# Opening of a three-layer kernel: the first shift and scale by feature tiles on VectorE, in place of two whole rows on TensorE

### What does this kernel compute?

```python
mod = silu(c) @ ada_w[0] + ada_b[0]            # 6 x 1024: the first two rows are shift and scale
h = x * (1 + scale) + shift                    # 256 x 1024
mq, mk, mv, gq, gk, gv, gg, glr = split(h @ w_in)   # 512,512,512,256,256,512,512,16 columns
log_gate = log_sigmoid(glr @ gk_w2 + gk_b) / 16
# chunked gated linear attention of gq, gk, gv; softmax attention of mq, mk, mv; output projection
```

### What was edited?

The weights of shift and scale are stored anew as eight pieces of 1 MB, one for each feature tile, with 128 columns of shift and 128 of scale. VectorE sums each piece over eight steps of 256 columns. TensorE turns the sum into two columns of PSUM (a sum over partitions), ScalarE adds the bias and makes that tile of `h`. Units 6, 7, 8 and 9 are kept open in four PSUM banks and take each tile of `h` as it comes; the low-rank unit, padded to 32 columns and spread over four column groups of the array, follows in the last tile. The loads of units 6 to 9 stand between the pieces in the queue. Behind the opening the order of the layer is set anew: `consts` comes after unit 10 instead of after unit 6, the modulation sums stand at other places, and the first modulation row after these two is loaded once piece 7 has landed.

```diff
 
         def ada_at(n, q):
-            if n < 2:
-                return S(4 * n + q, 2048)
...
+        def first_at(j):
+
+            return S(j, 8, 256)
+
         def start_sp(e):
+            def piece(j):
+                e.dma_start(S(j, 2048), A["ada_first"][j]).then_inc(*Q.arrive(f"in_c{j}", ("first", j)))
+
+            def half_x(i):
+                e.dma_start(flat(xT[:, 4 * i:4 * i + 4, :]), A["xT"][:, 1024 * i:1024 * i + 1024]).then_inc(
+                    *Q.arrive(f"in_x{i}", ("x", i)))
+
+            def unit_in(i):
+                load(e, ("e_proj", i), A["ev_in"][i])
+
             e.dma_start(tab[:, :], A["table"]).then_inc(*Q.arrive("in_tab", "tab_in"))
-            for n in range(2):
-                for q in range(4):
-                    e.dma_start(ada_at(n, q), A["ada"][n, q]).then_inc(*Q.arrive(f"in_a{4 * n + q}", ("ada", n, q)))
-            e.dma_start(flat(xT[:, :, :]), A["xT"]).then_inc(*Q.arrive("in_x", "x"))
+            piece(0)
+            half_x(0)
+            piece(1)
+            slots.ids, slots.i = [16], 0
+            load(e, ("e_proj", 12), A["ev_glr"])
+            slots.ids, slots.i = list(range(NS)), 0
+            unit_in(6)
+            piece(2)
+            unit_in(7)
+            piece(3)
+            unit_in(8)
+            half_x(1)
+            piece(4)
+            unit_in(9)
+            for j in range(5, 8):
+                piece(j)
 
         def start_act(e):
             e.wait_ge(*on("landed", "tab_in"))
             afn(e, cs[:, :, :], cond, ACT.Silu).then_inc(*C.up("ca"))
-            for n in range(2):
-                e.wait_ge(*on("ada_row", n))
-                afn(e, acc[:, n, 0:512], bank("ada_row", n)[:, :], ACT.Copy).then_inc(*C.up("ada_rowc", n))
+            e.wait_ge(*on("c_bias"))
+            for j in range(8):
+                e.wait_ge(*on("c_col", j))
+                for r in range(2):
+                    t = afn(e, mods[:, r, j:j + 1], bank("c_col", j)[:, r:r + 1], ACT.Identity, bias=mods[:, r, j:j + 1])
+                t.then_inc(*C.up("c_mod", j))
+                e.wait_ge(*C.now)
+                e.wait_ge(*on("landed", ("x", j // 4)))
+                afn(e, hT[:, j, :], xT[:, j, :], ACT.Identity, scale=mc(0, 1, j), bias=mc(0, 0, j)).then_inc(
+                    *C.up("e_h", j))
 
         def start_pool(e):
             e.memset(rtS[:, :, :], -2e38)
@@ -658,47 +686,103 @@
             warm(e, b, of, n, times)
 
         def start_pe(e):
-
-            def columns(n):
-                p = fill_bank(e, ("ada_col", n), ("mods", n))
-                e.wait_ge(*on("ada_rowc", n))
-                for j in range(4):
-                    t = mm(e, p[:, 2 * j:2 * j + 2], acc[:, n, j * 128:j * 128 + 128], sel_f, True, True, True)
-                t.then_inc(*P.up("ada_col", n))
-
+            cols, units = [6, 7], [0, 1, 2, 3]
+
+            def column(j):
+                banks.ids, banks.i = cols, j
+                p = fill_bank(e, ("c_col", j), ("c_mod", j))
+                e.wait_ge(*on("c_sum", j, 7))
+                for r in range(2):
+                    t = mm(e, p[:, r:r + 1], acc[:, j % 2, r * 128:r * 128 + 128], one_f, True, True, True)
+                t.then_inc(*P.up("c_col", j))
+
+            def part(i, ks):
+                key, by_feature = ("e_proj", i), E_UNITS[i][2]
+                u = unit(key, 8, 256)
+                for k in ks:
+                    if k == 0:
+                        banks.ids, banks.i = units, E_FIRST.index(i)
+                        fill_bank(e, key, ("e_ev", i))
+                        e.wait_ge(*on("landed", key))
+                    e.wait_ge(*on("e_h", k))
+                    for m in range(2):
+                        w, h = u[:, k, m * 128:m * 128 + 128], hT[:, k, :]
+                        if not by_feature:
+                            w, h = hT[:, k, m * 128:m * 128 + 128], u[:, k, :]
+                        t = mm(e, bank(*key)[:, m * 256:m * 256 + 256], w, h, k == 0 and m == 0, k == 7, True)
+                    if k == 7:
+                        t.then_inc(*P.up(*key))
+                        P.also("used", key)
+
+            def low_rank():
+                key = ("e_proj", 12)
+                u = unit(key, 8, 32)
+                banks.ids, banks.i = [4], 0
+                p = fill_bank(e, key, ("e_ev", 12))
+                e.wait_ge(*on("landed", key))
+                for k in range(8):
+                    r = 32 * (k % 4)
+                    t = mm(e, p[r:r + 32, 0:256], u[:, k, :], hT[:, k, :], k < 4, k > 3, True)
+                t.then_inc(*P.up(*key))
+                P.also("used", key)
+
+            e.wait_ge(*on("landed", "tab_in"))
+            warm(e, 5, tab, 512, 3)
+            column(0)
+            warm(e, 5, tab, 512, 1)
+            part(6, (0,))
+            column(1)
+            warm(e, 5, tab, 256, 1)
+            part(6, (1,))
+            part(7, (0,))
+            column(2)
+            part(7, (1,))
+            part(6, (2,))
+            part(7, (2,))
+            part(8, (0,))
+            column(3)
+            part(8, (1, 2))
+            for i in (6, 7, 8):
+                part(i, (3,))
+            part(9, (0,))
+            column(4)
+            part(9, (1, 2, 3))
+            part(6, (4,))
+            part(7, (4,))
+            column(5)
+            part(8, (4,))
+            part(9, (4,))
+            part(6, (5,))
+            column(6)
+            for i in (7, 8, 9):
+                part(i, (5,))
+            part(6, (6,))
+            column(7)
+            for i in (7, 8, 9):
+                part(i, (6,))
+            part(6, (7,))
+            part(7, (7,))
+            low_rank()
+            part(8, (7,))
+            part(9, (7,))
+            banks.ids, banks.i = list(range(8)), 5
+
+        def start_dve(e):
+            e.wait_ge(*on("landed", "tab_in"))
+            e.tensor_copy(mods[:, 0, :], modb[:, 0, :])
+            ts(e, mods[:, 1, :], modb[:, 1, :], 1.0, None, ALU.add).then_inc(*V.up("c_bias"))
             e.wait_ge(*on("ca"))
-            for n in range(2):
-                p = fill_bank(e, ("ada_row", n), ("ada_rowc", n))
-                for q in range(4):
-                    w = ada_at(n, q)
-                    e.wait_ge(*on("landed", ("ada", n, q)))
-                    for i in range(2):
-                        for f in range(2):
-                            r, k = 64 * f + 32 * i, 2 * q + i
-                            t = mm(e, p[r:r + 32, :], cs[:, 0, k:k + 1].broadcast_to([128, 32]),
-                                   w[:, i * 1024 + f * 512:i * 1024 + f * 512 + 512], q == 0, q == 3, True)
-                    if n == 0 or q != 1:
-                        if n == 0 or q < 3:
-                            warm(e, 7, tab, 512, 1)
-                    else:
-                        columns(0)
-                t.then_inc(*P.up("ada_row", n))
-            warm(e, 7, tab, 256, 1)
-            columns(1)
-            warm(e, 7, tab, 256, 1)
-
-        def start_dve(e):
-            for n in range(2):
-                e.wait_ge(*on("ada_col", n))
-                e.scalar_tensor_tensor(mods[:, n, :].rearrange("p (f j) -> p f j", f=2),
-                                       bank("ada_col", n)[:, 0:8].rearrange("p (j f) -> p f j", f=2), float(n),
-                                       modb[:, n, :].rearrange("p (f j) -> p f j", f=2), ALU.add, ALU.add).then_inc(
-                                           *V.up("mods", n))
-            e.wait_ge(*on("landed", "x"))
-            e.wait_ge(*V.now)
             for j in range(8):
-                ts(e, hT[:, j, :], xT[:, j, :], mc(0, 1, j), mc(0, 0, j), ALU.mult, ALU.add).then_inc(*V.up("e_h", j))
-            e.wait_ge(*V.now)
+                total = acc[:, j % 2, 0:256]
+                e.wait_ge(*on("landed", ("first", j)))
+                if j > 1:
+                    e.wait_ge(*on("c_col", j - 2))
+                ts(e, total, first_at(j)[:, 0, :], cs[:, 0, 0:1], None, ALU.mult).then_inc(*V.up("c_sum", j, 0))
+                for k in range(1, 8):
+                    e.wait_ge(*on("c_sum", j, k - 1))
+                    e.scalar_tensor_tensor(total, first_at(j)[:, k, :], cs[:, 0, k:k + 1], total, ALU.mult,
+                                           ALU.add).then_inc(*V.up("c_sum", j, k))
+            e.wait_ge(*on("e_h", 7))
             ts(e, xT[:, :, :], xT[:, :, :], ALPHA, None, ALU.mult).then_inc(*V.up("x_scaled"))
...
-                   (3072, 16, 1))
-
-        E_ORDER = (12, 6, 7, 8, 9, 10, 11, 0, 2, 4, 1, 3, 5)
+                   (3072, 32, 1))
+
+        E_FIRST, E_ORDER = (6, 7, 8, 9), (10, 11, 0, 2, 4, 1, 3, 5)
...
             for n, i in enumerate(E_ORDER):
-                if n == 2:
+                if n == 1:
                     e.dma_start(cst[:, 0:lo], A["consts"][:, 0:lo]).then_inc(*Q.arrive("in", "in"))
-                load(e, ("e_proj", i), A["ev_glr"] if i == 12 else A["ev_in"][i])
```

(102 more changed lines are left out.)

### What does the profiler show before the change?

The page is one execution under the profiler, slowest core; times in us unless marked ns, Lnnn a source line. Parts: engine busy times, 40 slices in busy tenths (PEclk is TensorE's granted clock), DMA queues, the critical chain, the costliest instruction groups (busy, mean ns, idle before and its releaser), DMA issues.

```text
span 1778.3 us, 25315 instructions
## 1 busy us (share of the span) xinstructions
PE 1706.2 (96%) x10220; PEld 1061.1 (60%) x10220; DVE 774.4 (44%) x1573; ACT 300.8 (17%) x657; POOL 45.7 (3%) x86
## 2 busy tenths in 40 slices
PE   7999999999999999998999999999999999999998
PEld 3876644454444438887946544544444377778884
DVE  2657522222221216887774222222221357735864
ACT  1111401000000003340123100100000231321121
POOL 0100000000000000000000000000000000000000
PEclk9999999999999999999999999999999999999999
DMA  9978799999999996774286999999999876323421
GB/s 403 373 294 325 296 423 423 425 425 425 424 425 425 425 378 236 304 301 187 98 342 278 420 423 425 423 425 425 425 425 425 368 292 237 118 95 125 159 77 49
DMA packets 82093, 576.81 MB, mean 324 GB/s; under 512 B 9133, under 2 KB 11437, under 8 KB 12849
## 3 DMA queue, kind: packets, MB, share of 16 engines
q1 hardware_dynamic: 70992, 494.68, 67.5%
q0 software_dynamic: 10976, 80.43, 11.8%
HBM read 574.01 MB, written 1.06 MB: 323 GB/s over the span
## 4 chain that ended last, share of the span: by engine, by line
PE 70%; DMA 15%; SPq 9%; DVE 3%; issue 2%; ACT 1%; DVEq 0%; ACTq 0%
PE ps L341 67%; DMA wbuf<-in_moe_gu 10%; SPq L1532 7%; DMA wP<-in_moe_gu 3%; PE ps L345 2%; DMA wbuf<-in_ev_in 2%; SPq L1551 1%; DVE hma L568 1%; ACT xT L348 0%; DVE gds L772 0%; PE ps L466 0%; DMA wbuf<-in_ada 0%; DVE hma L353 0%; SPq L1543 0%; ACT slab L348 0%
## 5 line engine op out<-in xcount | busy, mean ns | idle before, releaser
L341 PE MATMUL ps<-slab 128*128 128x128 f32 (+9 forms) x3336 | 559.8, 369 | 6.5 <-DMA slab<-in_moe_gu 2.9
L341 PEld LDWEIGHTS ps<-slab 128*128 128x128 f32 (+4 forms) x3336 | 350.1, 171 | 179.7 <-issue 165.5
L341 PE MATMUL ps<-hma,wbuf 128*128 128x256 f32 (+2 forms) x1616 | 355.3, 377 | 2.7 <-DVE hma L353 1.9
L341 PE MATMUL ps<-wbuf,slab 128*32 128x512 f32 (+3 forms) x1112 | 322.6, 606 | 22.8 <-DMA wbuf<-in_moe_gu 21.2
L341 PEld LDWEIGHTS ps<-hma,wbuf 128*128 128x128 f32 (+1 forms) x1616 | 296.8, 189 | 53.3 <-issue 10.3
L341 PEld LDWEIGHTS ps<-wbuf,slab 128*32 128x32 f32 (+2 forms) x1112 | 101.8, 135 | 168.4 <-issue 125.8
L348 ACT ACTIVATE slab<-ps 128x256 f32<-128x256 f32 (+3 forms) x113 | 50.4, 463 | 859.2 <-PE ps L341 840.3
L1790 DVE TENSOR_TENSOR slab<-ps,slab 128x256 f32<-128x256 f32 x44 | 18.7, 425 | 377.4 <-ACT slab L348 377.4
L568 DVE SCALAR_TENSOR_TENSOR hma<-wbuf,cs,hma 128x1024 f32<-128x1024 f32 x102 | 130.8, 1282 | 13.3 <-DMA wbuf<-in_ada 9.2
L341 PE MATMUL ps<-hma,cst 128*32 128x256 f32 (+3 forms) x424 | 120.5, 486 | 1.6 <-DVE hma L568 1.6
L341 PE MATMUL ps<-cst 128*32 128x512 f32 (+7 forms) x416 | 114.7, 505 | 1.5 <-DVE slab L3260 0.7
(11 more groups left out here) (293 smaller groups left out, 1453.3 us busy)
## 6 DMA issues: line engine op xcount, KB each, us to landing
wbuf<-in_moe_gu SPq DMA_DIRECT2D x90, 1024.0 KB, 24.4
slab<-in_moe_gu SPq DMA_DIRECT2D x64, 1024.0 KB, 22.6
wbuf<-in_ada POOLq DMA_DIRECT2D x60, 1024.0 KB, 5.6
wbuf<-in_moe_d SPq DMA_DIRECT2D x54, 1024.0 KB, 26.2
cst<-in_moe_gu SPq DMA_DIRECT2D x48, 1024.0 KB, 23.8
wbuf<-in_od_in SPq DMA_DIRECT2D x30, 1024.0 KB, 4.8
hma<-in_moe_gu SPq DMA_DIRECT2D x29, 1024.0 KB, 23.9
slab<-in_moe_d SPq DMA_DIRECT2D x23, 1024.0 KB, 14.8
```

Source lines behind the costliest of these rows:

```text
L341: return e.matmul(o, lhsT, rhs, start=start, stop=stop, skip_group_check=skip)
```

### How fast was the old version?

| what | value |
|---|---|
| time, median of 3 | 1786.57 us (1785.82 to 1787.94) |
| span of the profiled execution | 1778.3 us |
| TensorE matmul busy | 1706.2 us, 96% |
| VectorE busy | 774.4 us, 44% |
| ScalarE busy | 300.8 us, 17% |
| mean DMA rate | 324 GB/s |
| mean granted TensorE clock | 0.989 |

### What was expected?

Loads were taken to bind until about 42 us, then TensorE. A 10 us gain on the path, less about 2 us of waiting and 1 us more, left 7 us net: 1779.5 us, 8 in 10 between 1773 and 1788.

### Did it help?

Run time stayed within half a per cent, up by 0.33%.

The changed kernel is slower: 1788.3 us against 1784.0 us of the kernel before, medians of 22 runs each; the ratio is 1.0033, with a 95% interval of 1.0023 to 1.0044, so some 6 us (the two medians lie 4.3 us apart). 1779.5 us had been forecast, 7 us under the 1786.57 us that three runs of the kernel before had given; over 22 runs its median is the 1784.0 us. The profiled execution spans 1789.4 us.

A forecast was written before the change was run, and what follows sets the result against it.

The forecast's parts named there:

- what bounds the opening: Opening: loads at 428 GB/s bind until about 42 us, TensorE from 41.5 us; loads and matmuls of units 6 to 9 overlap modulation.
- The estimated prices: VectorE's sums in the opening: 0.46 us per 256-column step, 3.7 us per piece, ending near 43 us.
- the gain on the path: Start of unit 10, once the constants land near 53 us: 53.8 us instead of 63.6, so 10 us gained.
- VectorE has slack: Later modulation rows: VectorE, busy 12.8 of 20 us, begins 13 us later; TensorE waits about 2 us, 1 us more taken off.
- The rival named in the prediction: VectorE carries its whole 13 us delay into the sum that ended at 154.4 us: 1799 us; any slower outcome had 0.17.

### Why was the prediction wrong?

**The main cause.** The kernel became slower by 0.33% (interval 0.23 to 0.44%) because the change also set the even layer in a new order, in which TensorE asks VectorE for modulation sums that VectorE's own program places too late. Two runs show it from both sides. With six steps of those sums put at other places in VectorE's program (five earlier, one behind a bias that TensorE waits for), and nothing else changed, TensorE's three waits of 8.2 us shrank to 0.3 us and the changed kernel took 0.9989 of the time before (0.9970 to 1.0008) instead of 1.0033. With the old opening kept and only the new order taken over, the kernel before had the same three waits to the hundredth and took 1.0088 (1.0063 to 1.0113); that order costs it two more waits, of 3.2 and 3.7 us. The opening by feature tiles itself is worth having: with the new order in both, it is the difference between 1.0088 and 1.0033, about 10 us (3 to 16 by the two intervals), though the constants also load at different places in the two.

**Right: what bounds the opening, and that it is shortened.** The forecast had the opening bound by loads, with matmuls of the first projections now overlapping them. Loads run without a gap until the last piece, and the projections of units 6 to 9 do overlap them. The estimated prices were near: a 256-column step was put at 0.46 us and took 0.52 (seven in 3.61 us); VectorE's last sum was put near 43 us and ended at 44.7.

**Mis-sized: the gain on the path.** The sum had 10 us at the start of unit 10 (53.8 instead of 63.6 us); it was 3.8 (59.75 us). The last matmuls ended at 52.7 us, not 49.4: VectorE was 1.7 us later than forecast, and when the last tile of `h` was there (46.5 us) TensorE was still at work on two units' share of the tile before it, until 47.9. And the constants, put near 53 us, were there only at 57.9. That second error, though, cost nothing in the end: with the constants loaded ahead of unit 10 the kernel took 1.0052 (1.0033 to 1.0071), no better, since TensorE then waited 3.2 us for the next sum and ran unit 0 in 9.9 us instead of 7.2.

**Failed: "VectorE has slack".** The step that turned the forecast round was to take only 3 us off for VectorE's sums, 2 of them for a wait for the next sum, because its busy share was 12.8 of 20 us. For that next sum TensorE did not wait at all; but from 60 to 138 us it lost 10.5 us against the kernel before. 8.2 us of this are the three later waits for VectorE; most of the rest is matmuls at the lower clock, behind these waits and behind the wait for the constants. Busy share says what an engine could do if its work were free to move; it is not. VectorE idled 9.1 us (122.6 to 131.7 us) ahead of a bias that needed TensorE, with four steps of the next sum standing behind it, for which TensorE then waited 4.4 us. The diff showed such places: the last step of row 4 behind the copies that wait for TensorE's turn, and eight steps in one block behind the bias of row 4. The forecast's sum has no term for the new order; it priced only the opening and VectorE's later start.

**The rival named in the prediction** was that VectorE carries its 13 us delay into the last sum, for 1799 us. The direction was right, the mechanism was not. With the old opening and the new order VectorE was free from 31.5 us on, and the same waits of 1.52, 2.23 and 4.44 us stood in the trace; for the first sum after the opening TensorE waited 3.7 us there as well. So it is with the new opening once the constants no longer hide it: with the constants earlier and the six steps moved, TensorE waited 3.4 us for that first sum, whose steps stand behind the gates, and the ratio was 0.9984 (0.9968 to 0.9999). With that sum taken up one unit later as well it was 0.9929 (0.9902 to 0.9955), of which the trace of the layer accounts for about 2 us only.

**What stays open** is where the rest of that gain lies, and how much of what one trace shows is in the typical run. In the changed kernel TensorE goes on with the last sum 8.4 us later than in the kernel before (162.85 against 154.49 us), yet the timed loss is 4 to 8 us by the interval. One profiled execution was read of each kernel, and the two spans, 1778.3 and 1789.4 us, lie 11.1 us apart where the medians lie 4.3 us apart.

### What carries over to other kernels?

When an opening is rebuilt, read the order behind it as a change of its own: for every place where one engine asks another for a result, look at what stands ahead of that result in the other's program, and whether that itself waits for the first engine. Work that waits for nothing (here four steps of a sum) belongs ahead of work that waits, and the taking up of a sum belongs some matmuls behind the point at which it can be finished. A low busy share is slack only if the idle stretches lie ahead of the work that is wanted; the idle time before each group, and what ended it, tells that, the share doesn't.

### What did the runs show of the hardware?

A short wait of TensorE cost more than its length here. The rows of the changed kernel, by stage (us, TensorE busy, granted clock, DMA share, GB/s):

```profile
55.00:60.00 5.00, 2.04 (x3) 0.59 1.00 425
100.00:120.00 20.00, 16.03 (x93) 0.93 0.83 320
120.00:140.00 20.00, 15.36 (x68) 0.84 0.70 263
```

Around the waits the mean granted clock is 0.59 to 0.93 of full speed, a mixture of the two levels of 1.2 and 2.4 GHz; unit 1, behind a wait of 2.2 us, took 9.7 us and unit 3, behind one of 4.4 us, 8.4 us, against 8.17 us for unit 1 and 7.17 us for unit 3 with these waits gone. The Trainium skill, page "TensorE: Matmul & The Clock Gate", section "What's actually happening", says that the clock follows how busy TensorE has been recently and that the throttled state is the default; the trace agrees in that the clock fell at waits. It also fell where TensorE hardly waited: in the kernel before, unit 4 took 8.86 us from 109.15 us on, behind the small matmuls of a chunk, at a mean clock of 0.91 from 100 to 120 us.

```profile
109.15 8.86 PE L341 MATMUL ps<-wbuf,hma 128*128 128x256 f32 x32
```

So a unit's price in a sum should be the one of its place, not of the best place.
